# Two MLPs: first hidden unit and first weight terms taken ahead of the last token tile

**Trace summary.** The page is one execution under the profiler, slowest core; times in us unless marked ns, Lnnn a source line. Parts: engine busy times, 40 slices in busy tenths (PEclk is TensorE's granted clock), DMA queues, the critical chain, the costliest instruction groups (busy, mean ns, idle before and its releaser), DMA issues.

```text
span 3164.2 us, 48779 instructions
## 1 busy us (share of the span) xinstructions
PE 3095.8 (98%) x17764; PEld 2627.8 (83%) x17764; DVE 1998.6 (63%) x3750; ACT 1063.6 (34%) x2061; POOL 1427.5 (45%) x1220
## 2 busy tenths in 40 slices
PE   9999999999999999999999999999999999999998
PEld 7787878788987889888888888988889788888886
DVE  4757676655886212777777775555553777777766
ACT  3546464631133210422222222544331422222221
POOL 5534343326546324755555545311114755555534
PEclk9999999999999999999999999999999999999999
DMA  7211111052212112011111111000002011111111
GB/s 203 77 53 53 53 53 53 14 196 89 71 29 58 53 53 94 27 54 53 48 45 53 53 40 63 11 17 18 18 21 94 27 53 53 53 53 53 53 51 56
DMA packets 181817, 179.40 MB, mean 57 GB/s; under 512 B 50234, under 2 KB 163066, under 8 KB 181498
## 3 DMA queue, kind: packets, MB, share of 16 engines
q1 hardware_dynamic: 181566, 177.02, 17.6%
q10 hardware_dynamic: 96, 0.26, 0.0%
HBM read 160.12 MB, written 22.38 MB: 58 GB/s over the span
## 4 chain that ended last, share of the span: by engine, by line
PE 63%; DVE 3%; issue 1%; ACT 1%; POOL 0%; POOLq 0%; DVEq 0%; ACTq 0%
PE banks L2785 17%; PE banks L79 14%; PE banks L81 14%; PE banks L80 14%; PE banks L3601 2%; PE banks L3578 1%; PE banks L220 1%; PE banks L3535 0%; PE banks L3536 0%; PE banks L3517 0%; PE banks L3544 0%; POOL x L183 0%; DVE x L3021 0%; PE banks L2403 0%; DVE stats L168 0%
## 5 line engine op out<-in xcount | busy, mean ns | idle before, releaser
L3021 DVE TENSOR_TENSOR x<-x,banks 128x512 f32<-128x512 f32 x784 | 522.5, 687 | 242.1 <-PE banks L2785 232.4
L79 PE MATMUL banks<-winhi,xt_hi 128*128 128x512 f32 (+1 forms) x576 | 224.0, 389 | 9.3 <-ACT vz L995 3.8
L81 PE MATMUL banks<-winhi,xt_lo 128*128 128x512 f32 (+1 forms) x576 | 211.6, 367 | 0.0
L80 PE MATMUL banks<-winlo,xt_hi 128*128 128x512 f32 (+1 forms) x576 | 211.2, 367 | 0.0
L79 PE MATMUL banks<-h1t_hi,f1w_buf_hi 128*128 128x512 f32 x512 | 199.6, 390 | 1.6 <-issue 1.6
L79 PE MATMUL banks<-h3t_hi,f2w_buf_hi 128*128 128x512 f32 x512 | 199.5, 390 | 1.6 <-issue 1.6
L81 PE MATMUL banks<-h1t_hi,f1w_buf_lo 128*128 128x512 f32 x512 | 199.2, 389 | 0.0
L81 PE MATMUL banks<-h3t_hi,f2w_buf_lo 128*128 128x512 f32 x512 | 199.2, 389 | 0.0
L80 PE MATMUL banks<-h3t_lo,f2w_buf_hi 128*128 128x512 f32 x512 | 199.2, 389 | 0.0
L80 PE MATMUL banks<-h1t_lo,f1w_buf_hi 128*128 128x512 f32 x512 | 199.2, 389 | 0.0
L1018 ACT ACTIVATE scores<-scores,mixsmall 128x1024 f32<-128x1024 f32 (+2 forms) x128 | 122.8, 960 | 91.8 <-DVE mixsmall L1194 91.6
(11 more groups left out here) (555 smaller groups left out, 9327.3 us busy)
## 6 DMA issues: line engine op xcount, KB each, us to landing
f1w_raw<-in_w_ff SPq DMA_DIRECT2D x32, 1024.0 KB, 5.1
f2w_raw<-in_w_ff SPq DMA_DIRECT2D x32, 1024.0 KB, 5.1
winraw<-in_w_in SPq DMA_DIRECT2D x128, 128.0 KB, 2.5
gluw_raw<-in_ssm_w_glu SPq DMA_DIRECT2D x14, 512.0 KB, 4.2
x<-in_x SPq DMA_DIRECT2D x8, 512.0 KB, 6.4
wow_raw<-in_w_out SPq DMA_DIRECT2D x4, 1024.0 KB, 6.0
x<-in_x SPq DMA_DIRECT2D x1, 4096.0 KB, 14.0
gew_raw<-in_w_ple_gate SPq DMA_DIRECT2D x4, 1024.0 KB, 5.0
```

Source lines behind the costliest of these rows:

```text
L79: nc.tensor.matmul(out, a.hi, b.hi, start=start, stop=False)
L80: nc.tensor.matmul(out, a.hi, b.lo, start=False, stop=False)
L81: return nc.tensor.matmul(out, a.lo, b.hi, start=False, stop=stop)
L3021: nc.vector.tensor_tensor(xx, xx, chip.ps[:, 4 + 2 * (p % 2) + g, :], ALU.add).then_inc(s_acc, 1)
```

**Old kernel.**

| | before |
|---|---|
| median of 3 runs | 3166.83 us (3163.01 to 3167.14) |
| profiled execution, time | 3166.04 us |
| profiled execution, span | 3164.2 us |
| TensorE matmul busy | 3095.8 us, 98% |
| VectorE busy | 1998.6 us, 63% |
| GpSimd busy | 1427.5 us, 45% |
| ScalarE busy | 1063.6 us, 34% |
| chain that ended last | TensorE 63%, VectorE 3% of the span |

**Reference program.**

```python
def layer_norm(x, g, b):
    xf = x.astype(jnp.float32)
    mu = jnp.mean(xf, axis=-1, keepdims=True)
    var = jnp.mean(jnp.square(xf - mu), axis=-1, keepdims=True)
    y = (xf - mu) * lax.rsqrt(var + LN_EPS) * g.astype(jnp.float32) + b.astype(jnp.float32)
    return y.astype(x.dtype)

def sq_relu_mlp(h, w1, w2):
    return jnp.square(jax.nn.relu(h @ w1)) @ w2
...
    for layer in range(DEPTH_2):
...
        h = layer_norm(DN_ALPHA * h + mix, ln_mix_g[layer], ln_mix_b[layer])
        h = layer_norm(DN_ALPHA * h + sq_relu_mlp(h, w_ff1[layer], w_ff2[layer]), ln_ffn_g[layer], ln_ffn_b[layer])
```

**Modification.**

`product.act` and `product.dve` get the MLP's first work as a function. ScalarE now takes the first rectified unit, the first two weight terms and the first high part between tiles 6 and 7, and the second rectified unit, the other five terms and the rest of the high parts after the high parts of tile 7, ahead of its `rescale`. VectorE squares the first unit ahead of the low parts of tile 7. ScalarE's loop over the chunks starts at 1, with what is left of chunk 0 ahead of it. The eight identity products on TensorE go.

```diff
     def act(self, act, ahead):
...
-        for j in (NT - 2, NT - 1):
-            self.norm.high_parts(act, j)
-            self.norm.rescale(act, j)
-
-    def dve(self, dve, between=None):
+        self.norm.high_parts(act, NT - 2)
+        self.norm.rescale(act, NT - 2)
+        ahead(0)
+        self.norm.high_parts(act, NT - 1)
+        ahead(1)
+        self.norm.rescale(act, NT - 1)
+
+    def dve(self, dve, ahead, between=None):
...
-        for j in (NT - 2, NT - 1):
-            self.norm.low_parts(dve, j)
+        self.norm.low_parts(dve, NT - 2)
+        ahead()
+        self.norm.low_parts(dve, NT - 1)
...
             hidden_unit(0, 0, 3)
-            stay_awake(nc, chip, 4, 8)
...
-            product.act(act)
-            act.sem_inc(s_alo, 9)
...
+            def term_high(k):
+                ws2.high_part(act, 0, k, s_m2, OUTS + 2 * k + 2)
+
+            def ahead(part):
+                if part == 0:
+                    act.sem_inc(s_alo, 9)
+                    relu(0, 0, 0)
+                    term_high(0)
+                    term_high(1)
+                    first_high(0, 0)
+                    return
+                relu(0, 0, 1)
+                term_high(2)
+                term_high(3)
+                for i in range(4):
+                    sum_high(0, 0, i)
+                    if i < 3:
+                        term_high(4 + i)
+
+            product.act(act, ahead)
...
-            with act.Fori(0, NS) as n:
+            relus(0, 1)
+            sums_high(0, 1)
+            with act.Fori(1, NS) as n:
...
-            squared(0, 0, 0)
+            def ahead():
+                squared(0, 0, 0)
+
+            if latent is not None:
+                latent.angles(dve)
+                product.dve(dve, ahead, latent.cosines)
+            else:
+                product.dve(dve, ahead)
             squared(0, 0, 1)
             sums(0, 0)
```

More of the change, by code:

```diff
@@ L1459, in pe, with act @@
                 norm.turn(pe, j - 2)
-    def act(self, act):
+    def act(self, act, ahead):
         for j in range(NT):
@@ L2873, in _, with relu, first_high @@
                 latent.waves(act)
-            product.act(act)
-            act.sem_inc(s_alo, 9)
[L2877 to L2881, removed]
+            def relu(n, h, m):
+                act.wait_ge(s_m1, n * U1 + (M * h + m + 1))
+                act.wait_ge(s_alo, n * 18 + (9 * h + 4 + 2 * m))
+                nc.scalar.activation(r[:, m, :], chip.ps[:, M * h + m, :], ACT.Relu).then_inc(s_relu, 1)
+            def first_high(n, h):
                 act.wait_ge(s_sq, n * U1 + (M * h + 5))
@@ L2884, in relus @@
                 nc.scalar.activation(a.hi[:, h, 0, :], r[:, 0, 0:PAIR], ACT.Copy).then_inc(s_ahi, 1)
-            def sums_high(n, h):
[L2887 to L2894, removed]
+            def relus(n, h):
+                for m in range(2):
+                    relu(n, h, m)
+                first_high(n, h)
@@ new lines, in sum_high @@
+            def sum_high(n, h, i):
+                if i == 0:
+                    act.wait_ge(s_sq, n * U1 + (M * h + 6))
+                    nc.scalar.activation(hidden(a.hi, M * h + 1), r[:, 1, :], ACT.Copy).then_inc(s_ahi, 1)
+                elif i == 1:
+                    act.wait_ge(s_alo, n * 18 + (9 * h + 10))
+                    nc.scalar.activation(a.hi[:, h, 1, :], raw1[:, h, 1, :], ACT.Copy).then_inc(s_ahi, 1)
+                elif i == 2:
+                    act.wait_ge(s_alo, n * 18 + (9 * h + 12))
+                    nc.scalar.activation(sum_hi[:, h, 0, :], raw2[:, h, 0, :], ACT.Copy).then_inc(s_ahi, 1)
+                else:
+                    act.wait_ge(s_alo, n * 18 + (9 * h + 14))
+                    nc.scalar.activation(sum_hi[:, h, 1:3, :], raw3[:, h, :, :], ACT.Copy).then_inc(s_ahi, 1)
@@ new lines, in sums_high @@
+            def sums_high(n, h):
+                for i in range(4):
+                    sum_high(n, h, i)
+            def term_high(k):
[11 more added lines that the diff above has]
+                term_high(3)
+                for i in range(4):
+                    sum_high(0, 0, i)
+                    if i < 3:
+                        term_high(4 + i)
@@ L2967, in _ @@
         def _(dve):
[L2968 to L2972, removed]
             def hidden_unit(n, u):
```

**Effect.** Change in run time: +0.13%.

The changed kernel took 3169.84 us in the median of 22 runs, the kernel before 3165.27 us in 22 runs taken beside them: 1.0013 of the time before, with a 95% interval from 1.0007 to 1.0019. It is slower by 4.6 us (interval 2.2 to 6.0 us), inside the range given and within 0.2%. Single runs took 3162.77 to 3168.36 us before and 3163.98 to 3174.30 us changed, so the place of the loss is read from the traces, one execution of each kernel.

What follows compares the result with a forecast made beforehand. The prediction took TensorE's wait for VectorE's sums as the limit at each MLP's entry: about 1 us lost, 0.82 us returned, +0.2 us per MLP, +0.4 us for both, so 3167 us, range 3161.5 to 3171 us.

Steps and rivals of the forecast that it cites:

- the wait: TensorE, ahead of each MLP's first seven products, waits for VectorE's last first-half sum: 2.46 us, once per MLP.
- the likeliest case: Each MLP: first product about 1 us later, 0.82 us returned one round later; +0.2 us, +0.4 us for both.
- The sums beside GpSimd: VectorE's sums ahead of the first product: start 1.3 us sooner, lose 2.8 us beside GpSimd's low parts and conversion.
- The two ends: First product of an MLP: 0.3 us later if one sum slips through, 1.7 us later if none does.
- one free sum: One of VectorE's first two sums slips through without paying about 1.1 us beside GpSimd.
- The second wait: One round after the first wait, the same wait costs 0.82 us; returned because GpSimd is done sooner with the next weights.
- the way to slower: TensorE at the MLP entries: lower granted clock after idle time that identity products filled; no size given, chance of slower 0.09.

**Why the prediction was right in its range, and which term it left out.**

The forecast was no change, 3167 us, with a range of 3161.5 to 3171 us; measured were 3169.84 us, 4.6 us over the 3165.27 us of before. The place and the mechanism of the wait were right, but the term that makes the loss, the clock, was priced at nothing in the likeliest case. That the time lies in the range is in part luck: the change of 4.6 us is more than the 4.2 us that the range left above the 3166.83 us of before from which it was reckoned, and the kernel before took 3165.27 us when it was run beside the changed one.

- **What the change does to the time.** It is slower because TensorE now sits idle for 3.5 us in each MLP's entry and then runs for about 3 us at a granted clock of 0.50: the first seven products take 11.1 us instead of 9.7 in the second MLP, and 11.3 instead of 9.6 in the first. With the eight identity products put back and all else as changed, the clock stayed at 1.00, the products took 9.6 us, and the kernel took 3166.28 us, 1.0003 of before (0.9994 to 1.0012).
- **The sums beside GpSimd.** The prediction held that VectorE would begin its sums 1.3 us sooner and lose about 2.8 us, since each sum of two SBUF tensors waits for a GpSimd instruction. Measured: 1.32 us sooner and 2.6 us more (13.9 us against 11.3 for the nine VectorE instructions, sums and low parts, ahead of the first product). The forecast of the first product about 1 us later came out at 1.17 and 1.25 us. The two ends given beside it do not follow from these terms: 2.8 less 1.3 is 1.5 us and not 1.7, and one free sum of 1.1 us makes that 0.4 and not 0.3. With the weight terms moved behind the sums, so that GpSimd had no work beside them, the same nine took 3.6 us; and a sum beside GpSimd's low parts took 1.51 us in the kernel before while ScalarE was idle, which leaves GpSimd as the cause. The Trainium skill says the same in "SBUF — State Buffer", section "Who interferes with whom": a VectorE instruction with two SBUF inputs contends with a GpSimd instruction that reads SBUF, and one with at most one SBUF input does not, outside the two-port modes. The trace agrees on both: 1.51 us for 256 columns from SBUF beside GpSimd and 0.42 us without, while a product with a PSUM bank took 0.68 us in the midst of GpSimd's 6.11 us of low parts.
- **The second wait.** The prediction had the 0.82 us ahead of the second half's products come back, because GpSimd would be done sooner. It did: counted from the start of hidden unit 2, the last point that the change leaves alone, GpSimd's next conversion starts after 20.65 us instead of 25.21, the nine VectorE instructions of the second half take 3.6 us instead of 9.9, and that wait is gone in the changed kernel. With the identity products put back, the late first product (1.26 us) had shrunk to 0.25 us by the second half.
- **The step that failed.** The likeliest sum was +0.2 us per MLP (1 us lost at the first wait, 0.82 us returned at the second), with the granted clock at full speed; a lower clock was named only as the way to slower, since no row of the kernel before showed a drop. The rows read at the entry show none, but the same trace has drops elsewhere:

```profile
660.22 0.41 PE L830 MATMUL banks<-ident,scores 128*128 128x128 f32 x2 [3.42 <-DVE ystage_lo L1266]
...
661.00:665.00 4.00, 4.00 (x26) 3.16 (x26) 2.77 (x7) 1.14 (x3) 0.00 (x0) 0.57 1.04 397
```

There TensorE had idled for 3.42 us up to 660.22, and the granted clock was 0.57 in the mean from 661 to 665 us. By the sum's own terms the idle time at the entry came to about 3.5 us (the 2.46 us that the identity products partly filled, and 1 us more), so the term could have been priced from these rows. The clock fell behind it in both MLPs, which cost 1.6 and 1.5 us. In the traces that is +1.69 and +1.52 us per MLP, 3.2 us in all, where the sum gave 0.4.

- **Why neither part alone is at fault.** The kernel before without these eight identity products, and nothing else changed, took 3165.69 us against 3165.47 us: it idled for 2.30 and 2.35 us, and the clock stayed at 1.00. By the traces the removal without the move costs 0.02 us and the move without the removal 0.11 us; together they cost 3.2 us. That 2.3 us of idle time are always harmless is not shown. At about 1025 us, in code that no edit touched, all five traces have an idle stretch of 2.30 us. The clock stayed at 1.00 behind it in the two kernels without the move and fell in the three with it; why is not shown. The kernel before, then the changed one:

```profile
1027.16 1.94 PE L2403 MATMUL banks<-ident,y 128*128 128x128 f32 x16 [2.30 <-PEq L125]
1027.50:1031.00 3.50, 3.40 (x24) 2.85 (x23) 2.48 (x4) 2.07 (x4) 0.00 (x0) 1.00 0.79 235
...
1026.97 2.98 PE L2407 MATMUL banks<-ident,y 128*128 128x128 f32 x16 [2.30 <-PEq L125]
1027.50:1031.00 3.50, 3.50 (x16) 3.24 (x15) 2.41 (x4) 2.39 (x4) 0.00 (x0) 0.53 0.86 257
```

- **What stays open.** The traces of the two kernels differ by 4.2 us, of which 3.2 us lie behind the point where the change acts; the other 1.0 us was there before the first MLP's entry, in code that the change leaves alone. It goes with the clock there. The clock had been at half its rate for about 19.5, 23, 23, 26 and 30 us ahead of that point in the traces of the kernel before, of the removal alone, of the terms behind the sums, of the changed kernel and of the identity products put back; and the point came at 1318.6, 1319.3, 1319.3, 1319.6 and 1320.6 us. The mean granted clock over all runs sides with the traces: 0.9932 for the changed kernel (22 runs) and 0.9926 with the terms behind the sums, against 0.9953 before (27 runs), 0.9948 with the identity products back and 0.9947 with them only removed (11 runs each). The two drops at the MLPs' entries, each about 3 us at half the rate, account for about half of the 0.0021 between before and changed. Where the rest lies is not shown, and the interval of the ratio, 2.2 to 6.0 us, holds 3.2 us as well as 4.6 us.

**What to carry to other kernels.**

Before starting an engine's work sooner, ask whom it then runs beside: here the early weight terms set GpSimd to work at the very time when VectorE's first sums, on the path to the next product, had SBUF to themselves, and 1.3 us won became 1.2 us lost. Dummy products in a wait were worth nothing here where TensorE idled for 2.3 us without them, and 1.5 to 1.6 us where it idled for 3.5 us; so they are removed only after the wait is measured, with the clock behind it, and not because another edit is expected to shorten it. Whether idle time lowers the clock is looked up in the whole trace of the kernel before, not only at the place of the change. Where two parts of a change meet in one wait, each is timed alone and both together.

**What the runs showed of the hardware.**

- Idle stretches of TensorE of 3.53 and 3.54 us (changed kernel), and one of 3.06 us in each MLP with the weight terms behind the sums, were followed by about 3 us at a granted clock of 0.50; so was one of 3.42 us elsewhere in the kernel before. Stretches of 2.30 and 2.35 us at the MLPs' entries were followed by 1.00, but one of 2.30 us at about 1025 us was followed by a lowered clock in three traces of five (0.53 from 1027.5 to 1031 us in the changed kernel). One execution of each kernel was traced. Each drop at the MLPs cost 1.5 to 1.6 us on the seven products behind it.
- Two waits of 3.7 us with eight identity products (1.95 us) in them left 1.76 and 1.77 us idle and were followed by 1.00.
- Beside GpSimd's instructions VectorE's sums went one to one with them, and one sum lasted what was left of the GpSimd instruction that it met and some 0.3 us more: 1.5 us beside low parts of 512 columns, 2.1 us beside a conversion of 2048 columns, 0.63 us where 0.34 us of one was left (the sum at 2520.33 of the kernel before), against 0.42 us alone.
